# A streaming decoder block: 1 MB weight panels and a seven-slot ring against 2 MB pairs and a ring of four pairs

## Chip, cores and metric

One Trainium2 chip, 8 cores, one launch. The time is device microseconds of the slowest core. Every core runs the same program on its own data.

## What is computed

One layer of a hybrid decoder in float32: gated linear attention and multi-head latent attention side by side, their sum into the residual, and then a SwiGLU. Model width 2048, 256 tokens and 16 meta tokens, hidden width 5632. The part that the change touches is the SwiGLU, and the output projection just ahead of it:

```python
h_res = h_res + merged @ w_out[l]
h2 = rmsnorm(h_res, norm2_g[l])
gu = h2 @ w_gate_up[l]                       # 2048 x 11264
g, u = gu[..., :FF_HIDDEN], gu[..., FF_HIDDEN:]
h_res = h_res + (jax.nn.silu(g) * u) @ w_down[l]     # 5632 x 2048
return h_res[:, N_META:]
```

## The kernel before

**Tiling.** A core owns 64 tokens and, of the last projection, half of the 2048 output columns. There are four chunks of tokens and two halves, so eight cores. All else a core computes for its 64 tokens alone, and so it reads nearly all weights, 277 MB, from memory once.

**The stream.** The weights are cut on the host into panels of 128 partitions x 2048 float32, 1 MB each, 8 KB in a row for each partition. `stream_order` writes out the order by hand: `ORDER[p]` is the name and number of panel p. The last names are `WO` (output projection, 16 panels), `GU` (gate and up, 88 panels, 8 for each of eleven blocks of 1024 columns), `DN` (down, 21 panels) and `END` (the 22nd down panel in four quarters of 256 KB, each for one half of its rows and 512 columns). `P_GU` = 155 is the place of the first gate-and-up panel; in all there are 268.

**The ring.** Panel p goes into slot p mod 7 (`raw`, `RAW` = 7). SyncE alone issues the transfers (`stream`, line 332 on). For panel p it waits until panel p-7 is consumed (the semaphore `used`, which TensorE raises by one after each panel) and, in `landed`, until panel p-4 has landed (`UNDER_WAY` = 4). So up to four panels are under way at a time. Each slot has a semaphore `raw_in` of its own. A separate buffer of one panel, `whi`, lies right behind the slots; it takes the rounded high parts of weights that are split in two (`SPLIT`), the last of which is consumed long before the output projection.

**The work on a panel.** `own_panel` (L1138) waits for the landing and runs one matmul for each of 512 columns and each of the two row tiles in it: 64 stationary columns (the core's tokens), 512 moving ones; the two row tiles go to two halves of the PSUM partitions. The trace shows eight matmul records for a panel, as float32 is done in two passes. An output block of eight panels gathers in two PSUM banks; ScalarE and VectorE fold and scale it into `zs` (L557, L866, L864), and TensorE turns it back with eight transposes (`turn`, L1151), after the second panel of the next block, so `j % 8 == 1`. In the gate-and-up stage ScalarE and VectorE then make SiLU and product into `a`. Ahead of that stage stands the last turning of the output projection, after `GU` panel 0; VectorE adds the residual (L1083) and scales it by the gain (L1086), GpSimd squares it (L389), and after `GU` panel 4 TensorE adds up the squares (`norm2_sums`, L1509). `GU` panel 4 waits for the second half of the scaled input.

**The end.** `DN` uses `own_panel` with `a` as the stationary operand. The four quarters of the last panel have a loop of their own (L1538); ScalarE and VectorE take the result (L831, L1100), and SyncE writes 64 x 1024 out in two transfers (L381).

Of the kernel before, what the change touches and what calls it, by code (L numbers as in the profile page):

```python
# [36 lines left out]
P = 128  # L37
# [3 lines left out]
T = 64  # L41
# [18 lines left out]
FT = FF // P  # L60
# [13 lines left out]
PANEL = 2048  # L74
# [4 lines left out]
def stream_order():  # L79

    def part(name, a, b):
        return [(name, j) for j in range(a, b)]

    order = part("Q", 0, 3) + part("LK", 0, 1) + part("Q", 3, 4)
    beside = part("Q", 4, 8) + part("R", 0, 4)
    for i in range(4):
        order += part("C", i, i + 1) + beside[2 * i:2 * i + 2]
    beside = part("R", 4, 8) + part("CQ", 0, 4) + part("R", 8, 16) + part("ZB", 0, 8)
    for i in range(8):
        order += part("K", i, i + 1) + beside[3 * i:3 * i + 3]  # L90
    order += part("UQ", 0, 6) + part("ZB", 8, 16) + part("ZA", 0, 8)
    for i in range(8):
        order += part("UK", i, i + 1) + part("V", 2 * i, 2 * i + 2)
    order += part("ZA", 8, 16) + part("WA", 0, 16) + part("UV", 0, 4) + part("WB", 0, 16) + part("WO", 0, 16)
    return order + part("GU", 0, 8 * N_FB) + part("DN", 0, FT // 2 - 1) + part("END", 0, 4)


ORDER = stream_order()
AT = {panel: p for p, panel in enumerate(ORDER)}
PANELS = len(ORDER)  # L100

END_PIECES = (1, 3, 0, 2)
WIDTH = {"LK": KT * LK, "UK": PANEL // 2, "END": PANEL // 4}
STREAM = [panel for panel in ORDER if panel[0] not in WIDTH]
# [3 lines left out]
P_WA, P_UV, P_WB, P_WO, P_GU, P_DN = (AT[name, 0] for name in ("WA", "UV", "WB", "WO", "GU", "DN"))  # L108
# [6 lines left out]
END = [AT[name, b - 1] for name, _, b in BLOCKS]  # L115
BLOCK_OF = {(name, j): n for n, (name, a, b) in enumerate(BLOCKS) for j in range(a, b)}
B_Q, B_R, B_CQ, B_R1, B_ZB, B_UQ, B_ZB1, B_ZA, B_V, B_ZA1, B_WA, B_UV, B_WB, B_WO, B_GU, B_DN = (
    BLOCK_OF[panel] for panel in (("Q", 0), ("R", 0), ("CQ", 0), ("R", 8), ("ZB", 0), ("UQ", 0), ("ZB", 8), ("ZA", 0),
                                  ("V", 0), ("ZA", 8), ("WA", 0), ("UV", 0), ("WB", 0), ("WO", 0), ("GU", 0), ("DN", 0)))
# [21 lines left out]
RAW = 7  # L141

UNDER_WAY = 4


TURNED_X = (2, 3, 5, 6)

# [10 lines left out]
def build(nc, x_keys, x_own, lk, uk, last_panel, panels, w2, gains, consts, out):  # L158
    ctx = ExitStack()
    with ctx:  # L160
        named = {}

        def s(name):
            if name not in named:
                named[name] = ctx.enter_context(nc.semaphore(name))
            return named[name]
# [5 lines left out]
        def put(name, shape, dt=F32, at=None):  # L172
            size = -(-4 * int(np.prod(shape[1:])) // 32) * 32
            if at is None:
                at = top[0]
                top[0] += size
            assert BASE + at + size <= nc.sbuf_usable_end, (name, BASE + at + size - nc.sbuf_usable_end)
            return nc.alloc_sbuf_tensor_at(name, list(shape), dt, offset=BASE + at)

        raw = [put(f"raw{k}", [P, PANEL]) for k in range(RAW)]  # L180
        wlo = [put(f"wlo{k}", [P, PANEL], F32R, at=4 * PANEL * k) for k in range(RAW)]
        whi = put("whi", [P, PANEL], F32R)
        ident = put("ident", [P, P])
        ones = put("ones", [P, P])
        ones_r = put("ones_r", [P, 3 * T], F32R)
# [57 lines left out]
        at = put("at", [P, 2, GLA_HEADS * T])  # L243
# [59 lines left out]
        a = put("a", [P, FT, T], at=region + 8192)  # L303
# [6 lines left out]
        psum = ctx.enter_context(nc.psum_tensor("psum", [P, 8, 512], F32))  # L310

        raw_in = [s(f"raw_in{k}") for k in range(RAW)]
        hi_done, lo_done, used = s("hi_done"), s("lo_done"), s("used")
        block = ctx.enter_context(nc.Block())

# [3 lines left out]
        def width(p):  # L319
            return WIDTH.get(ORDER[p][0], PANEL)  # L320

        def landed(engine, p):
            engine.wait_ge(raw_in[p % RAW], 16 * (p // RAW + 1))

        def high_of(p):
            name, j = ORDER[p]
# [4 lines left out]
        @block.sync  # L331
        def _(sp):
            taken_panels = [0]

            def stream(a, b):
                for p in range(a, b):
                    if p >= RAW:
                        sp.wait_ge(used, p - RAW + 1)
                        landed(sp, p - UNDER_WAY)
                    name, j = ORDER[p]  # L340
                    if name == "LK":
                        src = lk
                    elif name == "UK":
                        src = uk[j]
                    elif name == "END":
                        src = last_panel[END_PIECES[j]]
                    else:
                        src = panels[taken_panels[0]]
                        taken_panels[0] += 1
                    sp.dma_start(raw[p % RAW][:, 0:width(p)], src).then_inc(raw_in[p % RAW], 16)  # L350

            def const(t, name):
                sp.dma_start(t, consts[name]).then_inc(s(f"{name}_in"), 16)

            sp.dma_start(gain[:, :], gains).then_inc(s("gain_in"), 16)
            sp.dma_start(x2[:, :, :], x_own).then_inc(s("x2_in"), 16)
            stream(0, 1)
            const(ident[:, :], "ident")
            for half in range(2):
                f = slice(half * (D // 2), (half + 1) * (D // 2))  # L360
                for j, (k0, n) in enumerate(KEY_TILES):
                    if j == 2:
                        sp.wait_ge(s("x_zero"), 1)
                    sp.dma_start(xs[0:n, j, f], x_keys[k0:k0 + n, f]).then_inc(s(f"x_in{j}_{half}"), 16)
                stream(half + 1, half + 2)
            stream(3, 4)
            const(unfold[:, :], "unfold")
            sp.dma_start(w2s[ROPE:LK, :], w2).then_inc(s("w2_in"), 16)
            const(dup[:, :, :], "dup")
            const(cos2[:, :], "cos2")  # L370
            const(sin2[:, :], "sin2")
            stream(4, RAW + 1)
            for rows in (LAST_1, LAST_2):
                sp.dma_start(xs[rows, 2, :], x_keys[2 * P:S, :]).then_inc(s("x_last_in"), 16)
            const(after[:, :], "after")
            const(rot2[:, :], "rot2")
            const(mask[:, :], "mask")
            stream(RAW + 1, PANELS)
            for c in range(2):
                sp.wait_ge(s(f"y_out{c}"), 1)  # L380
                sp.dma_start(out[:, c * 512:(c + 1) * 512], ys[:, c, :]).then_inc(s(f"out_done{c}"), 16)  # L381
            for c in range(2):
                sp.wait_ge(s(f"out_done{c}"), 16)
# [451 lines left out]
        def _(dve):  # L835
# [44 lines left out]
            for j, (_, n) in enumerate(KEY_TILES):  # L880
                last = V.tensor_scalar(diag[0:n, j, 0:n], ident[0:n, 0:n], rt[0:n, j:j + 1], None, ALU.mult)
# [222 lines left out]
        def _(pe):  # L1104
            M = nc.tensor.matmul
# [20 lines left out]
            def own_panel(name, j, stationary, nk=2):  # L1126

                p, n = AT[name, j], BLOCK_OF[name, j]
                _, first, end = BLOCKS[n]
                cols = PANEL // nk  # L1130
                if j == first and n >= 2:
                    pe.wait_ge(s("evac"), n - 1)
                landed(pe, p)
                w = raw[p % RAW][:, :].rearrange("p (k c) -> p k c", k=nk)
                for k in range(0, nk, 2):
                    for c in range(cols // 512):
                        for d in range(2):
                            last = M(psum[d * T:(d + 1) * T, 2 * (n % 2) + c, :], stationary(nk * (j - first) + k + d, c),  # L1138
                                     w[:, k + d, c * 512:(c + 1) * 512], start=j == first and k == 0,
                                     stop=j == end - 1 and k == nk - 2 and name != "DN")  # L1140
                last.then_inc(used, 1)
# [123 lines left out]
            for i in range(8):  # L1265
# [5 lines left out]
                for p in range(AT["K", i], AT["K", i] + 4):  # L1271
                    name, j = ORDER[p]
# [195 lines left out]
            for g in range(4):  # L1468
                p, n = AT["UV", g], BLOCK_OF["UV", g]
# [4 lines left out]
                w = raw[p % RAW][:, :].rearrange("p (k c) -> p k c", k=LT)  # L1474
                for h in range(4):
                    c = slice(h * DVM, (h + 1) * DVM)
                    for k in range(0, LT, 2):
                        for d in range(2):
                            last = M(psum[d * T:(d + 1) * T, 2 * (n % 2) + g % 2, c], c_mix[:, k + d, 4 * g + h, :], w[:, k + d, c],
                                     start=h == 0 and k == 0, stop=h == 3 and k == LT - 2)  # L1480
# [42 lines left out]
            for j in range(FT // 2 - 1):  # L1523
# [7 lines left out]
                if j == 8:  # L1531
                    for t in range(8):
                        c = t % 4
                        M(psum[0:T, 2 * (B_DN % 2) + t // 4, c * P:(c + 1) * P], x2[:, t, :], ident[:, :], start=False, stop=False)
            for q in range(4):
                d, c, p = 1 - q // 2, q % 2, AT["END", q]
                landed(pe, p)
                M(psum[d * T:(d + 1) * T, 2 * (B_DN % 2) + c, :], a[:, FT - 2 + d, :], raw[p % RAW][:, 0:512], start=False,  # L1538
                  stop=True).then_inc(used, 1)


# [110 lines left out]
```

## Time and profile before

| | us |
|---|---|
| median of 3 runs | 857.65 |
| the runs | 854.71, 857.65, 873.64 |
| the profiled execution | 860.43 |
| its span, slowest core (core 4) | 858.6 |
| spans of the eight cores | 845.2 to 858.6 |

The page and all rows below are of core 4, the slowest. A span runs from the first to the last instruction of a core. TensorE's busy time is 684.2 us of the 858.6, VectorE's 148.1, ScalarE's 170.1, GpSimd's 108.0. "idle before, releaser" names what a waiting engine's wait ended with; a DMA there is a landing. The granted clock is a share of 2.4 GHz: 1.00 or 0.50.

### The profile page before, as it was taken

The numbers are of one execution on the slowest core, as the hardware profiler recorded it, in microseconds if no ns is written. First come the engines' busy times: TensorE is split into PE (matmuls) and PEld (weight loads), VectorE is DVE, ScalarE is ACT, GpSimd is POOL, SyncE is SP. The second block draws the span as 40 slices with busy tenths as digits, with TensorE's granted clock in tenths as the row PEclk, the third lists the DMA queues.
The fourth block names the chain that finished last, engine by engine and source line by source line (L and its number), as shares of the span: only waits on it lengthen the run. The fifth ranks groups of instructions, "written<-read, shape, count | busy, mean of one in ns | idle before, by whom it ended". The sixth has DMA issues, their size and how long they took to land.

```text
span 858.6 us, 8831 instructions; the slowest of 8 cores (845.2 to 858.6 us)
## 1 busy us (share of the span) xinstructions
PE 684.2 (80%) x3696; PEld 325.1 (38%) x3696; DVE 148.1 (17%) x198; ACT 170.1 (20%) x274; POOL 108.0 (13%) x117
## 2 busy tenths in 40 slices
PE   3999999999999999998767658666665666676665
PEld 1677657755646664445212115211111111111221
DVE  0545442321112324101011110000000000000000
ACT  1645143334124433331000010000000000000000
POOL 2036300026003447200000000000000000000000
PEclk9899999999899999999999998999999999999999
DMA  8999999999999999999999999999999999999996
GB/s 231 313 333 309 281 321 334 328 332 332 335 328 336 335 334 332 337 336 336 334 331 331 328 332 327 339 322 334 334 327 324 331 331 333 334 326 327 335 335 205
DMA packets 40775, 277.90 MB, mean 324 GB/s; under 512 B 4816, under 2 KB 5584, under 8 KB 8064
## 3 DMA queue, kind: packets, MB, share of 16 engines
q1 hardware_dynamic: 40736, 277.34, 97.8%
q8 instruction: 29, 0.48, 0.2%
q14 instruction: 10, 0.08, 0.0%
HBM read 277.06 MB, written 0.26 MB: 323 GB/s over the span
## 4 chain that ended last, share of the span: by engine, by line
DMA 59%; PE 38%; issue 0%; SPq 0%; POOL 0%; DVE 0%; ACT 0%; DVEq 0%; POOLq 0%; ACTq 0%
DMA raw<-in_panels 58%; PE psum L1138 17%; PE psum L1117 4%; PE psum L1122 3%; PE psum L1118 3%; DMA xs<-in_keys 2%; PE psum L1166 1%; PE psum L1151 1%; PE psum L1448 1%; PE psum L1389 1%; PE psum L1185 1%; PE psum L1305 1%; PE psum L1509 0%; PE psum L1386 0%; PE psum L1449 0%
## 5 line engine op out<-in xcount | busy, mean ns | idle before, releaser
L1138 PE MATMUL psum<-raw,xg 128*64 128x512 f32 x704 | 173.8, 616 | 96.3 <-DMA raw<-in_panels 96.3
L1138 PEld LDWEIGHTS psum<-raw,xg 128*64 128x64 f32 x704 | 47.9, 139 | 213.1 <-DMA raw<-in_panels 135.3
L1138 PE MATMUL psum<-raw,h_own 128*64 128x512 f32 x480 | 114.1, 617 | 11.4 <-DMA raw<-in_panels 11.4
L1138 PEld LDWEIGHTS psum<-raw,h_own 128*64 128x64 f32 x480 | 32.4, 140 | 69.2 <-issue 54.7
L1138 PE MATMUL psum<-raw,a 128*64 128x512 f32 x168 | 42.1, 625 | 20.6 <-DMA raw<-in_panels 20.6
L1117 PE MATMUL psum<-h_hi,whi 128*128 128x272 f32 (+1 forms) x208 | 53.8, 294 | 0.0
L1118 PE MATMUL psum<-h_lo,whi 128*128 128x272 f32 (+1 forms) x208 | 52.5, 287 | 0.0
L866 DVE SCALAR_TENSOR_TENSOR zs<-psum,r2d,zs 64x1024 f32<-64x1024 f32 x11 | 14.0, 1276 | 210.7 <-ACT zs L557 210.7
L557 ACT ACTIVATE zs<-psum,r2d 64x1024 f32<-64x1024 f32 x11 | 12.2, 1111 | 187.6 <-PE psum L1138 187.6
L849 DVE TENSOR_TENSOR wlo<-raw,whi 128x2048 fp32r<-128x2048 f32 (+2 forms) x21 | 39.3, 1870 | 56.9 <-ACT whi L544 56.8
L1138 PE MATMUL psum<-raw,sa 128*64 128x512 f32 x128 | 32.5, 632 | 17.5 <-DMA raw<-in_panels 17.5
L1138 PE MATMUL psum<-raw,om 128*64 128x512 f32 x128 | 32.5, 633 | 16.9 <-DMA raw<-in_panels 16.9
L1117 PEld LDWEIGHTS psum<-h_hi,whi 128*128 128x128 f32 (+1 forms) x208 | 38.4, 185 | 4.9 <-issue 4.0
L864 DVE TENSOR_TENSOR zs<-psum,zs 64x1024 f32<-64x1024 f32 x13 | 15.8, 1216 | 139.8 <-ACT zs L557 139.8
L1118 PEld LDWEIGHTS psum<-h_lo,whi 128*128 128x128 f32 (+1 forms) x208 | 38.5, 185 | 0.0
L544 ACT ACTIVATE whi<-raw 128x2048 fp32r<-128x2048 f32 (+2 forms) x21 | 32.6, 1551 | 20.3 <-PE psum L1122 19.5
L557 ACT ACTIVATE zs<-psum 64x1024 f32<-64x1024 f32 x13 | 13.3, 1021 | 104.3 <-PE psum L1138 100.2
L1138 PEld LDWEIGHTS psum<-raw,a 128*64 128x64 f32 x168 | 11.3, 141 | 49.8 <-DMA raw<-in_panels 33.3
L1138 PE MATMUL psum<-raw,og 128*64 128x512 f32 x128 | 29.9, 601 | 0.0
L1138 PE MATMUL psum<-raw,u 128*64 128x512 f32 x128 | 29.0, 595 | 0.0
L1122 PE MATMUL psum<-h_hi,wlo 128*128 128x272 f32 (+1 forms) x208 | 28.2, 287 | 0.0
L1122 PEld LDWEIGHTS psum<-h_hi,wlo 128*128 128x128 f32 (+1 forms) x208 | 26.8, 185 | 0.0
(229 smaller groups left out, 697.8 us busy)
## 6 DMA issues: line engine op xcount, KB each, us to landing
raw<-in_panels SPq DMA_DIRECT2D x255, 1024.0 KB, 12.5
raw<-in_uk SPq DMA_DIRECT2D x8, 512.0 KB, 9.7
xs<-in_keys SPq DMA_DIRECT2D x4, 512.0 KB, 15.1
raw<-in_end SPq DMA_DIRECT2D x4, 256.0 KB, 5.2
raw<-in_lk SPq DMA_DIRECT2D x1, 640.0 KB, 22.8
x<-in_own SPq DMA_DIRECT2D x1, 512.0 KB, 6.3
xs<-in_keys SPq DMA_DIRECT2D x2, 128.0 KB, 13.5
out<-ys SPq DMA_DIRECT2D x2, 128.0 KB, 2.3
```

Source lines behind the costliest of these rows:

```text
L544: A(high_of(p), raw[p % RAW][:, 0:width(p)], ACT.Copy).then_inc(hi_done, 1)
L557: A(o, psum[T:2 * T, 2 * (n % 2):2 * (n % 2) + banks, :], ACT.Copy, **({} if scale is None else {"scale": scale[T:2 * T, :]})).then_inc(s( ...
L849: V.tensor_tensor(wlo[p % RAW][:, 0:n], raw[p % RAW][:, 0:n], high_of(p).bitcast(F32), ALU.subtract).then_inc(lo_done, 1)
L864: V.tensor_tensor(o, even, o, ALU.add).then_inc(s("evac"), 1)
L866: V.scalar_tensor_tensor(o, even, scale[0:T, :], o, ALU.mult, ALU.add).then_inc(s("evac"), 1)
L1117: M(o, w, rhs_hi[:, k0 + k, :], start=start and k == 0, stop=False)
L1118: M(o, w, rhs_lo[:, k0 + k, :], start=False, stop=False)
L1122: last = M(psum[0:step, KEYS + c, 0:S], lo[:, k, c * step:(c + 1) * step], rhs_hi[:, k0 + k, :], start=False, stop=stop and k == nk - 1)
L1138: last = M(psum[d * T:(d + 1) * T, 2 * (n % 2) + c, :], stationary(nk * (j - first) + k + d, c), w[:, k + d, c * 512:(c + 1) * 512], start ...
L1151: last = TR(psum[:, TURN, t * T:(t + 1) * T], zs[:, t * P:(t + 1) * P], ident[0:T, 0:T])
L1166: last = TR(psum[:, TURNED_X[f % 4], k0:k0 + n], xs[0:n, j, f * P:(f + 1) * P], ident[0:n, 0:n])
L1185: last = M(psum[:, b, 0:S], w2s[ROPE:LK, t * P:(t + 1) * P], lr[ROPE:LK, :], start=True, stop=True)
```

## The change

From the first gate-and-up panel on, two panels come with one transfer. The seven slots and `whi` behind them are seen as one tensor `wide` of eight slots, that is four pairs. A pair's semaphore is `pair_in`. Pair q (panels `P_GU` + 2q and the next) goes into slots (2q + 2) mod 8 and the one behind, so the first pair takes slots 2 and 3. It is issued once the earlier tenants of both slots are consumed (for the first four pairs, whose slots were filled in the order of the old ring, the table `FREED` gives the count) and once panel p-4 has landed, which from the third pair on means the whole pair two ahead. 109 panels are 54 pairs and a single one, the last down panel. The four quarters stay single transfers, with a semaphore each. TensorE waits for a pair's semaphore at each of its panels, and otherwise does the same work in the same order. The rest of the stream, up to the output projection, is as before.

```diff
+SLOTS = 8
+FREED = {0: P_GU - 4, 1: P_GU - 2, 2: P_GU - 1, 3: P_GU}
...
         whi = put("whi", [P, PANEL], F32R)
+        wide = put("wide", [P, SLOTS, PANEL], at=0)
...
+        pair_in = [s(f"pair_in{k}") for k in range(SLOTS // 2)]
...
         def landed(engine, p):
-            engine.wait_ge(raw_in[p % RAW], 16 * (p // RAW + 1))
+            if ORDER[p][0] == "END":
+                engine.wait_ge(s(f"end_in{ORDER[p][1]}"), 16)
+            elif p >= P_GU:
+                q = (p - P_GU) // 2
+                engine.wait_ge(pair_in[q % 4], 16 * (q // 4 + 1))
+            else:
+                engine.wait_ge(raw_in[p % RAW], 16 * (p // RAW + 1))
+
+        def panel(p):
+            if p < P_GU:
+                return raw[p % RAW][:, :]
+            return wide[:, (p - P_GU + 2) % SLOTS, :]
...
-            stream(RAW + 1, PANELS)
+            stream(RAW + 1, P_GU)
+            for p in range(P_GU, AT["END", 0], 2):
+                q, n = (p - P_GU) // 2, min(2, AT["END", 0] - p)
+                sp.wait_ge(used, FREED[q] if q < 4 else p - SLOTS + 2)
+                landed(sp, p - UNDER_WAY)
+                first, t = (2 * q + 2) % SLOTS, STREAM.index(ORDER[p])
+                sp.dma_start(wide[:, first:first + n, :], panels[t:t + n].rearrange("n p c -> p n c")).then_inc(pair_in[q % 4], 16)
+            for j in range(4):
+                p = AT["END", j]
+                sp.wait_ge(used, p - SLOTS + 1)
+                landed(sp, p - UNDER_WAY)
+                sp.dma_start(panel(p)[:, 0:512], last_panel[END_PIECES[j]]).then_inc(s(f"end_in{j}"), 16)
...
-                w = raw[p % RAW][:, :].rearrange("p (k c) -> p k c", k=nk)
+                w = panel(p).rearrange("p (k c) -> p k c", k=nk)
...
-                M(psum[d * T:(d + 1) * T, 2 * (B_DN % 2) + c, :], a[:, FT - 2 + d, :], raw[p % RAW][:, 0:512], start=False,
+                M(psum[d * T:(d + 1) * T, 2 * (B_DN % 2) + c, :], a[:, FT - 2 + d, :], panel(p)[:, 0:512], start=False,
```

SyncE's row at the start of the stage, before: the last two output-projection panels (slots 6 and 0) and the first four gate-and-up ones (slots 1 to 4), each with the semaphores that it waits for.

```order
L350 DMA raw6_55<-in_panels 128x2048 [waits raw_in2,used]
L350 DMA raw0_49<-in_panels 128x2048 [waits raw_in3,used]
L350 DMA raw1_50<-in_panels 128x2048 [waits raw_in4,used]
L350 DMA raw2_51<-in_panels 128x2048 [waits raw_in5,used]
L350 DMA raw3_52<-in_panels 128x2048 [waits raw_in6,used]
L350 DMA raw4_53<-in_panels 128x2048 [waits raw_in0,used]
```

The same place after:

```order
L364 DMA raw6_55<-in_panels 128x2048 [waits raw_in2,used]
L364 DMA raw0_49<-in_panels 128x2048 [waits raw_in3,used]
L398 DMA wide_64<-in_panels 128x2x2048 [waits raw_in4,used]
L398 DMA wide_64<-in_panels 128x2x2048 [waits raw_in6,used]
L398 DMA wide_64<-in_panels 128x2x2048 [waits pair_in0,used]
L398 DMA wide_64<-in_panels 128x2x2048 [waits pair_in1,used]
```

The first pair waits for the landing that the first panel waited for, and it brings the second panel with it. The third pair is the first that waits for a pair.

SyncE's row at the end of the program, before: the last two whole down panels, the four quarters (`in_end`), and the result.

```order
L350 DMA raw3_52<-in_panels 128x2048 [waits raw_in6,used]
L350 DMA raw4_53<-in_panels 128x2048 [waits raw_in0,used]
L350 DMA raw5_54<-in_end 128x512 [waits raw_in1,used]
L350 DMA raw6_55<-in_end 128x512 [waits raw_in2,used]
L350 DMA raw0_49<-in_end 128x512 [waits raw_in3,used]
L350 DMA raw1_50<-in_end 128x512 [waits raw_in4,used]
L381 DMA out<-ys_161 64x512 [waits y_out0]
```

The same place after:

```order
L398 DMA wide_64<-in_panels 128x2x2048 [waits pair_in3,used]
L398 DMA wide_64<-in_panels 128x2048 [waits pair_in0,used]
L403 DMA wide_64<-in_end 128x512 [waits pair_in0,used]
L403 DMA wide_64<-in_end 128x512 [waits pair_in1,used] x2
L403 DMA wide_64<-in_end 128x512 [waits pair_in2,used]
L406 DMA out<-ys_162 64x512 [waits y_out0]
```

The last pair and the single panel stand ahead of the quarters; the second and third quarter now wait for one and the same landing, that of the last pair.

## Rows read from the trace of the kernel before

**Rows 1.** The page: head, busy times, slices of the span, queue.

```profile
span 858.6 us, 8831 instructions; the slowest of 8 cores (845.2 to 858.6 us)
PE 684.2 (80%) x3696; PEld 325.1 (38%) x3696; DVE 148.1 (17%) x198; ACT 170.1 (20%) x274; POOL 108.0 (13%) x117
...
PE   3999999999999999998767658666665666676665
...
DMA  8999999999999999999999999999999999999996
...
q1 hardware_dynamic: 40736, 277.34, 97.8%
```

**Rows 2.** The chain that ended last: the page's shares by engine, then its last pieces (start, us, what).

```profile
DMA 59%; PE 38%; issue 0%; SPq 0%; POOL 0%; DVE 0%; ACT 0%; DVEq 0%; POOLq 0%; ACTq 0%
...
839.53 11.06 DMA raw<-in_panels
850.59 0.14 issue
850.73 1.94 PE psum L1138 x8
```

**Rows 3.** Timeline of TensorE, start of the stage (start, us, instruction xcount [idle before <-releaser]).

```profile
508.89 1.94 PE L1138 MATMUL psum<-raw,xg 128*64 128x512 f32 x8 [1.82 <-DMA raw<-in_panels]
510.76 0.71 PE L1151 MATMUL psum<-ident,zs 64*128 64x64 f32 x8
511.91 1.94 PE L1138 MATMUL psum<-raw,xg 128*64 128x512 f32 x8 [0.44 <-DMA raw<-in_panels]
...
521.97 1.94 PE L1138 MATMUL psum<-raw,xg 128*64 128x512 f32 x8 [1.74 <-DMA raw<-in_panels]
523.70 4.24 PE L1509 MATMUL psum<-ones,x2sq 128*64 128x1 f32 x61
```

**Rows 4.** SyncE's waits from 507 us to the end: total, times, longest.

```profile
SPq L323 <- DMA raw<-in_panels: 302.8, 109, 4.4
...
SPq L350 <- PE psum L1138: 0.5, 2, 0.3
```

**Rows 5.** Transfers from 507 to 842 us: GB/s in 40 slices, mean, queue.

```profile
GB/s 329 327 325 329 337 342 325 316 326 340 332 331 344 331 333 319 328 323 328 318 337 339 332 327 332 340 331 340 329 330 311 337 338 315 337 334 329 342 330 338
DMA packets 15202, 110.79 MB, mean 331 GB/s; under 512 B 1687, under 2 KB 1687, under 8 KB 1687
...
q1 hardware_dynamic: 15191, 110.63, 99.5%
```

**Rows 6.** Timeline of TensorE from 798 us to the end.

```profile
802.56 7.06 PE L1138 MATMUL psum<-raw,a 128*64 128x512 f32 x24 [2.00 <-DMA raw<-in_panels]
...
842.22 1.94 PE L1138 MATMUL psum<-raw,a 128*64 128x512 f32 x8 [0.77 <-DMA raw<-in_panels]
845.70 1.94 PE L1138 MATMUL psum<-raw,a 128*64 128x512 f32 x8 [1.55 <-DMA raw<-in_panels]
848.21 1.94 PE L1138 MATMUL psum<-raw,a 128*64 128x512 f32 x8 [0.57 <-DMA raw<-in_panels]
850.73 1.94 PE L1138 MATMUL psum<-raw,a 128*64 128x512 f32 x8 [0.58 <-DMA raw<-in_panels]
852.50 2.00 PE L1538 MATMUL psum<-raw,a 128*64 128x512 f32 x8
```

**Rows 7.** Windows at the end (busy per engine, then PEclk, DMA share, GB/s).

```profile
844.20:845.20 1.00, 0.00 (x0) 0.00 (x0) 0.00 (x0) 0.00 (x0) 0.00 (x0) 1.00 1.03 426
...
845.70:846.20 0.50, 0.50 (x4) 0.21 (x6) 0.00 (x0) 0.00 (x0) 0.00 (x0) 1.00 0.88 348
846.20:846.70 0.50, 0.50 (x6) 0.21 (x4) 0.00 (x0) 0.00 (x0) 0.00 (x0) 1.00 0.54 209
846.70:847.20 0.50, 0.50 (x6) 0.06 (x2) 0.00 (x0) 0.00 (x0) 0.00 (x0) 1.00 0.49 90
```

**Rows 8.** Issues of the whole run: KB each, median us from issue to landing.

```profile
gain<-in_gains SPq DMA_DIRECT2D x1, 28.0 KB, 1.9
```

**Rows 9.** Window in which every third panel is a half-size one (same columns).

```profile
260.00:300.00 40.00, 40.00 (x251) 25.21 (x250) 10.52 (x18) 18.64 (x33) 17.09 (x15) 1.00 0.99 337
```

**Rows 10.** Windows behind TensorE's longest pause near the end (same columns).

```profile
802.60:806.00 3.40, 3.40 (x8) 0.96 (x10) 0.00 (x0) 0.00 (x0) 0.00 (x0) 0.50 0.99 337
806.00:807.00 1.00, 1.00 (x8) 0.40 (x6) 0.00 (x0) 0.00 (x0) 0.00 (x0) 1.00 1.02 377
```

More of the change, by code:

```diff
@@ L344, in stream @@
                         src = uk[j]
-                    elif name == "END":
-                        src = last_panel[END_PIECES[j]]
                     else:
```

## The prediction

> **What bounds the kernel now.** I read the page first, its busy times and its slices [rows 1]. TensorE is busy for 80% of the span, but the core's DMA queue carries 277 MB and is in use 97.8% of the time, and the chain that ended last is 59% transfers [rows 2]. The reader should see that "PE 80%" is an average: the last slices have PE at 6 tenths and DMA at 9.
>
> The change lies in the last stage, from the first gate-and-up panel to the end. Its first matmul starts at 508.89, the last whole panel's at 850.73 [rows 3, 6]: 341.8 us for 108 steps of one panel, 3.165 us each. SyncE's waits of that stretch [rows 4] say who sets the pace: 302.8 us for landings, 0.5 us for TensorE. So the seven slots are not short here: an eighth slot has nothing to give. In the stage 16 engines are busy 99.5% of the time at 331 GB/s [rows 5]. TensorE takes 1.94 us for a panel that stands alone, and 1.77 us from one panel's start to the next when they run back to back (850.73 to 852.50) [rows 6], so it is idle for 1.2 us of every 3.17.
>
> The trace also shows that the transfer engines themselves could do more. In the closing microseconds, when other cores are at or near their end, this core moves 426 GB/s for a microsecond [rows 7], against 331 in the stage [rows 5]: 22% of what 16 busy engines can carry is lost to waiting somewhere behind them, in memory that others use too.
>
> Last, the times. The profiled execution took 860.43 us, its span 858.6 us, so 1.8 us lie around it. The median of the runs shown is 857.65, that is 2.78 less. The sum below is made against 860.43 and then moved by 2.78.
>
> **The change part by part.**
>
> *Fewer, larger transfers.* 109 panels come in 55 transfers in place of 109, so 54 go. What could each have cost? All queued descriptors follow one another: the queue's share in the stage is 99.5% [rows 5], so every gap between transfers, the idle time of engines included, is at most 0.5% of 342 us, 1.7 us in all. Half as many transfers could give back at most that. I take 0, since what SyncE itself spends on an issue lies beside transfers under way. The Trainium skill's page "DMA: Bandwidth & Descriptors" (Anatomy of one DMA) puts a fixed cost of about 2 us on a DMA; by it 54 fewer would be 108 us less. The measured share of 99.5% leaves no room for that while several are under way, so I don't follow it.
>
> *What is under way.* Before, panel p is asked for when p-4 has landed: three panels are then queued, and four after the issue. After, a pair is asked for when the pair two ahead has landed, so at that moment only one pair, 2 MB, is queued. In other words the even panel of each pair is asked for one panel (3.17 us) later than now; the odd one at the same landing as now. Is 2 MB enough to cover an issue? On average yes: 2 MB last 6.33 us, and the program's first transfer, 28 KB into an empty queue, landed after 1.9 us [rows 8], of which its data are under 0.1, so about 1.8 us pass between an issue and its bytes. With 3 to 3.5 MB under way, in the stretch where half-size panels come among whole ones, share and rate are 0.99 and 337 GB/s [rows 9], as good as anywhere. But 16 engines don't end together. The tail shows it [rows 7]: at 845.7 a panel has landed whole and two whole panels and two small pieces (2.5 MB) are nominally left, yet already 0.5 us later the share falls to 0.54, and 0.49 then: most engines had done their part long before the last one. That is the state in which every pair will now be asked for. From 845.7 to 847.2 the mean share is (0.88+0.54+0.49)/3 = 0.64, so over the 1.8 us of an issue 0.65 us of 16 engines' time may be lost for each pair, 10% of 6.33 us. Against it stands the 22% above: engines that pause leave memory to the others and to the neighbouring core, and these can run at up to 426. Ends: 0 (all made up), and 53 x 0.65 = 34 us (nothing made up). Since 10% is well inside 22%, and the nearest row with less under way [rows 9] shows no loss, I take +1.0 us.
>
> *The ring.* The new waits on consumed panels are for the slots' older tenants, seven and eight panels back. TensorE consumes a panel within 2 us of landing, and the landing wait beside it asks for a pair that is newer. The first four pairs (the table FREED) are the same case: the panels that must be consumed landed at least one panel before. Nothing: SyncE waited 0.5 us for TensorE in the whole stage [rows 4], and at most one panel's step of 3.17 us is taken from the distance that it had.
>
> *The stage's start.* The first panel now counts as landed with the second, so the first matmul moves from 508.89 to 511.91 [rows 3]. Behind it stand the turning of the last output block (510.76 to about 513.7), VectorE's residual and its scaled copy and GpSimd's squares. The second half of the copy is needed at the fifth panel (521.97) and the squares at 523.70 [rows 3], so 3 us are covered by more than 5. The SiLU blocks' turnings come after the second panel of a block, which is the second of a pair, and keep their place. Nothing.
>
> *The end.* This is on the path. Order of the last panels: 19th and 20th down panel as a pair, the 21st alone, then four quarter pieces. Before, they start at 845.70, 848.21, 850.73, and the pieces at 852.50 [rows 6]. After, both of the pair are there at 848.21: the second starts at 849.98, the single one at 851.75 and the pieces at 853.52, since TensorE has no pause left. The last whole panel landed at 850.59 [rows 2], and the four pieces ran without a pause 1.02 us earlier, so they are there as well. So the end moves by 1.02 us. The pieces' own transfers are asked for at landings that exist before, the second of them at 848.2 in place of 845.7, with its turn in the slowest engine only after 851: covered.
>
> *TensorE's clock.* Between pairs TensorE is idle 6.33 - (1.77 + 1.94) = 2.6 us. Now its pauses there are mostly 0.4 to 1.8 us [rows 3, 6]; after the one of 2.00 us, before 802.56, the granted clock was 0.50 (1.2 GHz) from 802.6 to 806.0 and three panels took 7.06 us [rows 6, 10] in place of 2 x 1.77 + 1.94 = 5.48: 1.6 us more. I expect such falls before very many pairs. Within the stage they are covered: 5.3 us and a turning of 0.7 are still under 6.33. At the end they aren't: a pause of 2.3 us stands ahead of the last pair. Ends 0 and 1.6 us (a fall shortens the next pause and so tends to skip a pair); I take half, 0.8.
>
> Sum: 860.43 + 0 + 1.0 + 1.02 + 0.8 = 863.3; less 2.78, 860.5 us.
>
> **The rivals.**
>
> A, engines run dry (slower). Place: the 1.8 us after each pair's landing. For it: the shares of 0.54 and 0.49 in rows 7. Against it: the 22% of reserve. It decides if the pause costs more than others make up; at half made up it is 17 us in place of my 1: 860.5 - 1 + 17 = 876.5 us.
>
> B, the pair's rows lie apart in memory. A pair's source is two blocks of 1 MB, so each engine now hops by 1 MB with every 8 KB in place of reading on. Nothing in the trace shows such a hop. The price is bounded by what the rate does anyway: the lowest slice of the stage is 311 GB/s, the highest 344 [rows 5], against 331. At 311 the stage is 6.4% longer, +22 us: 882.5; at 344, 13 us less. The Trainium skill's page "DMA: Bandwidth & Descriptors" (Latency and other measured facts) warns of large powers of two: 207 in place of 214 GB/s at a pitch of 512 KB, 164 at 2 MB. By it the stage would lose 3% and more, +10 us at least. Its pitch is from partition to partition, which here stays 8 KB.
>
> C, larger transfers run better (faster). For it: 22% are lost somewhere, and a different pattern might lose less. If the stage ran at its best slice of 344 GB/s it would end 13 us sooner: 847.5 us. Against it: descriptors stay at 8 KB, and engines have no gaps that merging could close.
>
> D, TensorE becomes the bound: were the clock to stay at 1.2 GHz, a pair would take 2 x 2 x 1.77 = 7.1 us against 6.33, 0.75 us x 53 = 40 us: 900.5. Against it: rows 10 show the clock back at 1.00 right after a stretch of full work.
>
> **How the numbers follow.** Chances: my forecast 0.72, A 0.11, B 0.06, C 0.08, D 0.03. The time is the forecast's, 860.5. The forecast's own spread is what runs of one kernel differ by (854.7 to 857.7 is shown) and the unsized cost of the pauses, about 855 to 866. The range must hold 8 in 10, so it reaches toward A and C: 851 to 872. A measurement tells about 2% (17 us) from no change: faster than 840.5 is only the far part of C, 0.03; slower than 874.8 takes most of A, B and D and the forecast's tail, 0.10; the rest, 0.87, is within.
>
> **What would show it.** Right: the stage's transfer rate within 1% of 331 GB/s; TensorE starting two panels per landing, idle some 2.5 us between pairs, with many stretches of halved clock; the pieces starting 5.3 us or more after the last pair's landing (4.3 before). Wrong by A: DMA share under 0.97 in the stage with a lower rate. By B: share 1.00 and a rate under 325. By C: a rate over 338. The whole falls if SyncE waits for TensorE for more than a few us in the stage.

## The result: 0.5% slower

In 22 executions of each kernel the changed one takes 1.0052 times as long as the one before (95% interval 1.0036 to 1.0068), that is 3.1 to 5.8 us, 4.5 in the middle. The forecast was 2.9 us more than the median of then, no change within 2%. Every version has executions in which two or more cores end about 20 us later than the rest; ratios leave these executions out (not for e1, e2 and e4, which have no others, and whose 1.021, 1.024 and 1.023 say nothing of the edit), and beside them stands the mean span of the quiet cores, those that are not late, with its standard error.

| us | before | after |
|---|---|---|
| profiled execution | 860.43 | 858.91 |
| its span, slowest core | 858.6 (core 4) | 857.1 (core 2) |
| mean of the eight spans | 851.1 | 852.2 |

The rows below are of core 2 of the changed kernel. The page (busy times, slices, queue):

```profile
span 857.1 us, 8723 instructions; the slowest of 8 cores (844.9 to 857.1 us)
...
PE 701.0 (82%) x3696; PEld 335.4 (39%) x3696; DVE 148.1 (17%) x198; ACT 169.9 (20%) x274; POOL 108.2 (13%) x117
...
PEclk9899999999999999999999989989898989877888
...
q1 hardware_dynamic: 39872, 277.33, 97.6%
...
wide<-in_panels SPq DMA_DIRECT2D x54, 2048.0 KB, 12.5
```

TensorE has 17 us more of busy time for the same 3696 matmuls [rows 1], and the granted clock sinks in the last third. The queue has the same share. Transfers from 507 to 842 us, and SyncE's waits from 507 us on:

```profile
DMA packets 14370, 110.89 MB, mean 331 GB/s; under 512 B 842, under 2 KB 842, under 8 KB 842
...
q1 hardware_dynamic: 14360, 110.74, 99.1%
```

```profile
SPq L332 <- DMA wide<-in_panels: 320.3, 55, 9.3
...
SPq L398 <- PE psum L1163: 0.7, 2, 0.4
```

Against [rows 4, 5]: 331 GB/s in both, 99.1% in place of 99.5, and SyncE waits as before for landings alone. Nothing in the stage's mean tells the two kernels apart. They differ at its two ends. The start, windows (busy per engine, then PEclk, DMA share, GB/s):

```profile
505.00:508.00 3.00, 1.75 (x8) 0.29 (x5) 0.15 (x1) 1.19 (x2) 0.00 (x0) 1.00 1.01 336
508.00:511.50 3.50, 0.00 (x0) 0.02 (x1) 1.06 (x1) 1.12 (x1) 0.00 (x0) 0.64 0.93 323
511.50:515.00 3.50, 3.49 (x8) 0.83 (x8) 0.00 (x0) 0.00 (x0) 0.00 (x0) 0.50 0.78 208
```

Here the deep queue of single panels gives way to pairs, and for 3.5 us the engines run at a share of 0.78. From 507 to 551 us the rate is 318 GB/s, in the kernel before (core 4, last row) 330:

```profile
507.00:551.00 44.00, 33.09 (x190) 14.76 (x192) 4.30 (x5) 5.25 (x7) 1.54 (x1) 0.88 0.97 318
551.00:595.00 44.00, 30.61 (x132) 9.68 (x128) 3.40 (x4) 2.99 (x4) 0.00 (x0) 0.92 1.00 336
...
771.00:815.00 44.00, 33.39 (x119) 9.69 (x116) 1.70 (x2) 1.49 (x2) 0.00 (x0) 0.76 1.00 329
```

```profile
507.00:551.00 44.00, 33.66 (x194) 16.26 (x192) 4.30 (x5) 5.46 (x7) 1.55 (x1) 0.92 1.00 330
```

318 against 330 over 44 us are 1.6 us of transfers. The end, TensorE's timeline:

```profile
831.26 4.43 PE L1163 MATMUL psum<-wide,a 128*64 128x512 f32 x16 [1.96 <-DMA wide<-in_panels]
837.47 4.43 PE L1163 MATMUL psum<-wide,a 128*64 128x512 f32 x16 [1.78 <-DMA wide<-in_panels]
844.21 6.53 PE L1163 MATMUL psum<-wide,a 128*64 128x512 f32 x24 [2.30 <-DMA wide<-in_panels]
850.56 2.33 PE L1563 MATMUL psum<-wide,a 128*64 128x512 f32 x8
```

One piece of 24 matmuls is the last pair and the single panel, run without a pause from 844.21. The quarters start 6.35 us after it; in [rows 6] they start 4.29 us after the 20th panel. A panel takes 2.1 us and the quarters 2.33, not 1.77 and 2.00, as the clock stands at 0.81 (first view below). The transfer engines, meanwhile, had ended closer together than before: between the last two landings of whole panels, at 844.2 and 846.6, their share is 0.73 and then 0.94 (second and third row).

```profile
806.00:850.00 44.00, 34.25 (x134) 12.26 (x136) 0.00 (x0) 0.00 (x0) 0.00 (x0) 0.81 0.95 323
...
844.20:845.20 1.00, 0.99 (x4) 0.38 (x6) 0.00 (x0) 0.00 (x0) 0.00 (x0) 0.81 0.73 279
845.20:846.60 1.40, 1.40 (x8) 0.49 (x6) 0.00 (x0) 0.00 (x0) 0.00 (x0) 0.81 0.94 291
846.60:849.20 2.60, 2.60 (x12) 0.82 (x10) 0.00 (x0) 0.00 (x0) 0.00 (x0) 0.81 0.59 196
```

In the kernel before it is 0.33 there. That is its lowest core; the other seven have 0.49 to 0.63, and those of the changed kernel 0.75 to 1.00.

```profile
848.20:850.60 2.40, 1.94 (x8) 0.48 (x8) 0.00 (x0) 0.00 (x0) 0.00 (x0) 1.00 0.33 128
```

**A measure for the end.** Spans differ by 13 us among the cores of one execution, so an effect of 2 us is read better inside a core: the time from the landing of the last whole panel (its last of 16 completions) to the end of the span, the *end stretch*. Means over the eight cores of each profiled execution:

| kernel | end stretch, us | the last whole panel landed at, us |
|---|---|---|
| before | 8.05 | 843.1 |
| after | 10.04 | 842.2 |

The end stretch is 2.0 us longer, and the stream ends no later (0.9 us sooner).

### The profile page after: what moved, and what is told of

The parts are those of the page before. It is cut to its first block, busy times and chain, and to the rows that moved or that the text cites. A ratio compares the mean times of both kernels' runs of the same rounds, so it can differ in the third digit from the quotient of the medians.

```text
span 857.1 us, 8723 instructions; the slowest of 8 cores (844.9 to 857.1 us)
## 1 busy us (share of the span) xinstructions
PE 701.0 (82%) x3696; PEld 335.4 (39%) x3696; DVE 148.1 (17%) x198; ACT 169.9 (20%) x274; POOL 108.2 (13%) x117
## 4 chain that ended last, share of the span: by engine, by line
DMA 62%; PE 36%; SPq 0%; issue 0%; DVE 0%; ACT 0%; DVEq 0%; ACTq 0%
DMA wide<-in_panels 38%; DMA raw<-in_panels 22%; PE psum L1163 16%; PE psum L1142 4%; PE psum L1147 4%; PE psum L1143 4%; DMA xs<-in_keys 2%; PE psum L1191 1%; PE psum L1176 1%; PE psum L1330 1%; PE psum L1278 1%; PE psum L1210 1%; PE psum L1331 0%; PE psum L1332 0%; PE psum L1352 0%
## 5 line engine op out<-in xcount | busy, mean ns | idle before, releaser
L1163 PE MATMUL psum<-wide,xg 128*64 128x512 f32 x704 | 189.4, 687 | 79.0 <-DMA wide<-in_panels 79.0
L1163 PEld LDWEIGHTS psum<-wide,xg 128*64 128x64 f32 x704 | 56.8, 155 | 200.9 <-issue 108.5
L1163 PE MATMUL psum<-raw,h_own 128*64 128x512 f32 x480 | 113.0, 612 | 10.7 <-DMA raw<-in_panels 10.7
L1163 PE MATMUL psum<-wide,a 128*64 128x512 f32 x168 | 47.9, 722 | 15.1 <-DMA wide<-in_panels 15.1
L1163 PEld LDWEIGHTS psum<-wide,a 128*64 128x64 f32 x168 | 14.5, 158 | 46.5 <-issue 26.0
```

## The experiments

The theory (T1 in the texts): the transfers cost the same, the end costs 2 us because TensorE gets the last two panels at once and at a lower clock, and the start may cost 1 to 2 us. Rivals: large transfers run slower or faster (T2), a short queue costs all through the stage (T3), the lowered clock has nothing to do with pauses (T4). The first four ran on one chip, the next four on a second, the last two on a third.

**e1: two transfers in place of one, at the same moment**

```diff
-                sp.dma_start(wide[:, first:first + n, :], panels[t:t + n].rearrange("n p c -> p n c")).then_inc(pair_in[q % 4], 16)
+                for i in range(n):
+                    sp.dma_start(wide[:, first + i, :], panels[t + i]).then_inc(one_in[(p + i - P_GU) % SLOTS], 16)
```

SyncE waits for both panels of the pair two ahead, TensorE for one panel.

> As the changed kernel, but each pair comes as two transfers of 1 MB issued one behind the other at the pair's moment, each with its own semaphore, and TensorE takes each panel as it lands. Theory T1 (the change costs at the two ends of the stage: TensorE gets the last two panels of the pair at once, and the transfer engines pause once when the deep queue gives way to pairs): the cost of the end goes, that of the start stays: +1 to +2 us on the kernel before, ratio 1.001 to 1.002. Rival T2 (transfers of 2 MB themselves run slower): ratio 1.000. Rival T3 (asking for two panels at one moment, with only 2 MB queued then, costs all through the stage): ratio 1.005 as in the changed kernel.

The end stretch is 8.05 us, as before. The quiet cores, 34 of them, take 840.1 +- 0.3 us, against 840.3 +- 0.3 for the kernel before on this chip. T3 falls: asking for two panels at one moment costs nothing measurable, under 1 us. T1's one or two us of the start aren't seen either. With single panels the clock stayed up too, at 0.99 or 1.00 in the stage on all eight cores (core 7):

```profile
551.00:820.00 269.00, 176.06 (x792) 50.44 (x790) 15.72 (x19) 13.85 (x19) 0.00 (x0) 1.00 1.00 340
```

**e2: TensorE takes panels in pairs, nothing else**

```diff
                 landed(pe, p)
+                if p >= P_GU and (p - P_GU) % 2 == 0 and p + 1 < AT["END", 0]:
+                    landed(pe, p + 1)
```

> The kernel before with its transfers of 1 MB, seven slots and four under way; alone TensorE waits, at the first panel of each pair of the last stage, for the second one as well. T1: the end is later by 1.0 us at full clock and up to 2.5 us at the lower clocks of the changed kernel, ratio 1.002 to 1.003, and the granted clock falls between pairs as in the changed kernel. T2 and T3 (the transfers or the queue): ratio 1.000.

End stretch 9.53 us, 1.5 more than before, though every transfer is as before. Core 6 of it, a quiet one that ended at 843.5, TensorE's timeline:

```profile
824.13 3.65 PE L1140 MATMUL psum<-raw,a 128*64 128x512 f32 x16 [2.17 <-DMA raw<-in_panels]
830.60 6.89 PE L1140 MATMUL psum<-raw,a 128*64 128x512 f32 x24 [2.82 <-DMA raw<-in_panels]
837.32 1.94 PE L1540 MATMUL psum<-raw,a 128*64 128x512 f32 x8
```

After a pause of 2.82 us three panels take 6.89 us in place of 5.48: the clock had fallen. The granted clock of the stage is 0.84 to 0.90 on all eight cores, 0.98 to 0.99 before. The stage of this core, then of the kernel before (core 4):

```profile
551.00:820.00 269.00, 199.50 (x792) 70.04 (x794) 16.77 (x20) 13.84 (x19) 0.00 (x0) 0.85 1.00 340
```

```profile
551.00:820.00 269.00, 173.79 (x772) 50.18 (x768) 17.00 (x20) 14.95 (x20) 0.00 (x0) 0.99 1.00 330
```

The clock fell to 0.50 there 10 to 16 times on each core, as against 13 to 16 times in the changed kernel, 1 to 3 times in the kernel before and 0 to 2 times in e1. So these falls come with taking panels in pairs, not with the large transfers. On six of the eight cores a third level, 0.81, adds to them; the last section comes back to it. The quiet cores' mean is 841.0 +- 0.4, 0.7 more than before: of T1's sign, and no proof by itself.

**e3 and e10: the changed kernel with single transfers for its last five whole panels**

```diff
+ONES = P_GU + 104
...
-            for p in range(P_GU, AT["END", 0], 2):
+            for p in range(P_GU, ONES, 2):
...
+            for p in range(ONES, AT["END", 0]):
+                sp.wait_ge(used, p - SLOTS + 1)
+                landed(sp, p - UNDER_WAY)
+                sp.dma_start(panel(p), panels[STREAM.index(ORDER[p])]).then_inc(s(f"one_in{p - ONES}"), 16)
```

> The changed kernel with its last five whole down panels as single transfers again, so that TensorE takes them one by one. T1: 2 to 3 us less than the changed kernel, ratio 1.002 to 1.003. T2 and T3: as the changed kernel within 1 us, ratio 1.004 to 1.005.

Ratio 0.9991 (0.9962 to 1.0020), from two executions of this kernel; quiet cores 840.0 +- 0.3, against 840.3 +- 0.3 before; end stretch 8.07 us. Nothing is seen of the changed kernel's loss, though 52 of the 54 pairs are still there. Core 6 of it, TensorE's timeline:

```profile
829.05 1.94 PE L1170 MATMUL psum<-wide,a 128*64 128x512 f32 x8 [0.98 <-DMA wide<-in_panels]
832.03 1.94 PE L1170 MATMUL psum<-wide,a 128*64 128x512 f32 x8 [1.05 <-DMA wide<-in_panels]
834.63 1.94 PE L1170 MATMUL psum<-wide,a 128*64 128x512 f32 x8 [0.66 <-DMA wide<-in_panels]
836.41 1.98 PE L1570 MATMUL psum<-wide,a 128*64 128x512 f32 x8
```

The last whole panel starts at once with its landing, 8.0 us ahead of the end (842.6), at full clock. I had expected 1.002 to 1.003 for the cost of the start; it is nearer to none. On the third chip:

> The changed kernel with its last five whole down panels as single transfers, once more: is it faster than the kernel before? T1: the same within 1 us, ratio 0.998 to 1.001, since nothing but the end distinguishes the two; T2 (large transfers give something back that the end hid): ratio under 0.998.

Quiet cores 851.3 +- 0.5 (38), before 850.7 +- 0.4 (62); end stretch 8.33 us. It doesn't beat the kernel before on either chip, so T2 with a gain falls as well.

**e4 and e5: single panels, but three or two under way**

```diff
-                        landed(sp, p - UNDER_WAY)
+                        landed(sp, p - (3 if p >= P_GU else UNDER_WAY))
```

(e5 with 2 in place of 3.)

> The kernel before with at most three panels under way, not four, from the first gate-and-up panel on; nothing else. T3: a shorter queue costs, ratio 1.002 to 1.006. T1: the stage's rate stays at 331 GB/s, ratio 0.998 to 1.001, with the 16 engines closer together at the end (DMA share over 0.65 between the last two whole panels).

Quiet cores 840.7 +- 0.4 against 840.3 +- 0.3; end stretch 8.3 us. Three under way, 2 MB queued when the next is asked for, is as good as four within the error. The engines do end closer together, as T1 said: between the last two whole panels their share is 0.69 to 0.94 on the eight cores, in the kernel before 0.33 to 0.63.

> The kernel before with at most two panels of 1 MB under way from the first gate-and-up panel on, so that 1 MB is queued at the moment of an issue, half of what pairs leave. It puts a price on a queue that is too short. T1: it costs here (at most 1.8 us of 3.17 for each panel): DMA share of the stage 0.85 to 0.97, rate 300 to 328 GB/s, ratio 1.005 to 1.03; so the pairs' 2 MB are just enough. T3: a loss of over 5%, ratio over 1.03, since with pairs a part of it is seen already.

Ratio 1.0536 (1.0450 to 1.0622), 2.4 points more than T1's upper end and past T3's 1.03. The share is in the stated band (0.93 to 0.96 on the eight cores), the rate lies across its lower edge of 300 (296 to 305 GB/s). The slowest core, the stage:

```profile
551.00:820.00 269.00, 165.46 (x680) 45.88 (x680) 16.57 (x19) 14.57 (x19) 0.00 (x0) 0.94 0.93 296
```

This is the edge that rival A was about. With 1 MB queued at the issue the engines do run dry, and the rate falls to some 300 GB/s; with 2 MB it is 334 (e8, below). T3 named this size of loss for the case that pairs already show a part of it; e1, e4 and e8 don't bear that out, so I underrated how steep the edge is, and the pairs are still on its safe side.

**e6: each partition's row of a pair in one piece of 16 KB**

```diff
+                    sp.dma_start(wide[:, first:first + 2, :].rearrange("p n c -> p (n c)"), pairs[q]).then_inc(pair_in[q % 4], 16)
```

The host lays a pair's two panels side by side.

> The changed kernel with the pair's two panels side by side in memory, so that each partition's row is one of 16 KB in place of two of 8 KB that lie 1 MB apart. T1: the same as the changed kernel within 1 us. T2 (the hop of 1 MB, or the size of a piece, matters): 3 us or more away from the changed kernel, and the stage's rate over 335 GB/s.

**e7: three pairs under way**

```diff
-                landed(sp, p - UNDER_WAY)
+                landed(sp, p - (6 if q >= 4 else UNDER_WAY))
```

> The changed kernel with three pairs under way in place of two (4 MB queued at the moment of an issue). T1: as the changed kernel within 1 us. T3: back to the kernel before plus the end, 2 us or more less than the changed kernel, and a DMA share closer to 1.

**e8: the changed kernel beside them**

> The changed kernel once more, beside the kernel before on this chip. T1 (the end: 2 us, as TensorE gets the last pair at once): ratio 1.002 to 1.004, and from the last whole panel's landing to the core's end some 2 us more than before. T3 (the queue costs all through the stage): ratio 1.005 or more, with that stretch as before.

| | ratio | quiet cores, us | end stretch, us | stage on the slowest core |
|---|---|---|---|---|
| before | | 850.0 +- 0.2 | | |
| e8, changed | 1.0035 (0.9990 to 1.0081) | 852.6 +- 0.4 | 9.80 | share 0.99, 334 GB/s |
| e6, rows of 16 KB | 1.0040 (0.9996 to 1.0083) | 851.4 +- 0.5 | 9.37 | share 1.00, 334 GB/s |
| e7, three pairs | 1.0010 (0.9969 to 1.0052) | 852.4 +- 0.4 | 10.82 | share 1.00, 334 GB/s |

The stage (551 to 820 us) on the slowest core of e6, then of e7:

```profile
551.00:820.00 269.00, 188.09 (x782) 60.90 (x780) 17.01 (x20) 14.96 (x20) 0.00 (x0) 0.90 1.00 334
```

```profile
551.00:820.00 269.00, 207.62 (x776) 65.55 (x778) 17.00 (x20) 14.95 (x20) 0.00 (x0) 0.78 1.00 334
```

The same 334 GB/s with a hop of 1 MB and without one (rival B, and T2), and with half as much again under way (rival A, and T3). The ratios alone wouldn't part these three; the rates and quiet cores do to 1 or 2 us. The quiet means hang on where one cuts off: with cores up to 858 us those of e6 and e8 are 850.7 and 851.9, with cores up to 866 us 852.0 and 852.8. Quiet cores of the changed kernel are about 2.5 +- 0.5 us later than before; its end stretch is 1.75 us longer.

**e9: TensorE's pauses filled**

```diff
                 own_panel("DN", j, lambda k, c: a[:, k, :])
+                if j % 2 and j < 19:
+                    for c in range(2):
+                        for d in range(2):
+                            M(psum[d * T:(d + 1) * T, MISC, :], x2[:, d, :], x2[:, 8 * c:8 * c + 8, :], start=True, stop=True)
```

> The changed kernel with one panel's worth of idle matmuls on the residual (written to a PSUM bank that nothing reads any more) after every second down panel but the last pair, so that TensorE's pause ahead of each down pair shrinks from some 2.3 us to some 0.6. It parts the two terms of the end. T1 with both terms (handing over two panels at once, 1.0 us; a lowered clock, the rest): from the last whole panel's landing to the end 9.1 us as the mean of the cores, against 8.05 before and 10.0 with the change; the clock is back at 1.00 in the down panels. Rival T4 (the lowered clock has nothing to do with the pauses): 10.0 us as in the changed kernel, with the clock as low as there.

Ratio 1.0058 (1.0039 to 1.0076), end stretch 11.29 us: a miss for T1. The cores fell into three kinds. Core 0, windows and timeline:

```profile
795.00:845.00 50.00, 46.24 (x214) 21.44 (x211) 0.00 (x0) 0.00 (x0) 0.00 (x0) 0.97 0.97 325
```

```profile
837.36 1.89 PE L1557 MATMUL psum<-x 128*64 128x512 f32 x8
839.93 5.37 PE L1163 MATMUL psum<-wide,a 128*64 128x512 f32 x24 [0.69 <-DMA wide<-in_panels]
845.14 1.94 PE L1567 MATMUL psum<-wide,a 128*64 128x512 f32 x8
```

Core 1 of the same execution, its last pair and single panel:

```profile
836.86 7.07 PE L1163 MATMUL psum<-wide,a 128*64 128x512 f32 x24 [2.08 <-DMA wide<-in_panels]
```

Core 2:

```profile
795.00:845.00 50.00, 50.00 (x202) 25.36 (x200) 0.00 (x0) 0.00 (x0) 0.00 (x0) 0.81 1.00 331
```

```profile
842.97 2.48 PE L1557 MATMUL psum<-x 128*64 128x512 f32 x8
845.07 6.68 PE L1163 MATMUL psum<-wide,a 128*64 128x512 f32 x24
851.38 2.48 PE L1567 MATMUL psum<-wide,a 128*64 128x512 f32 x8
```

On core 0 the clock stays up, the three last panels take 5.37 us, and the end stretch is 8.9 us; core 7 is alike at the end, with 8.4. On cores 1 and 6 a pause of 2.1 and 2.0 us was left ahead of the last pair, the clock fell to 0.50 behind it, and the end stretch is 10.6 us. On cores 2 to 5 the clock is 0.81 although TensorE has no pause at all; three panels' work per pair then takes all of 6.3 us, TensorE itself becomes late, and the end stretch is 11.7 to 14.7 us. So the filling made the falls to 0.50 fewer (0 to 2 on a core in its last 72 us, 1 to 4 in the changed kernel) and didn't end them, and the level of 0.81 doesn't need pauses: T4 holds for that level.

**The end stretch by granted clock.** Five profiled executions take pairs and fill nothing: the changed kernel, e2, e6, e7 and e8. Their forty cores, sorted by the granted clock from the last pair's landing until 4.5 us before the end:

| granted clock | cores | end stretch, us | mean |
|---|---|---|---|
| 1.00 | 15 | 8.1 to 9.0 | 8.8 |
| 0.81 (on one core at first 1.00) | 13 | 9.7 to 11.1 | 10.3 |
| 1.00, with a fall to 0.50 | 7 | 9.3 to 10.7 | 10.3 |
| 0.81, with a fall to 0.50 | 5 | 11.3 to 11.8 | 11.6 |

In the kernel before all eight cores have 8.0 or 8.1 us, at 1.00. So two panels at once cost 0.8 us at full clock, and a lowered clock 1.5 us more, of either kind.

## Why the forecast came out

- **What bounds the stage** (landings): right. SyncE waited 0.7 us for TensorE, the rate is 331 in both, and e6, e7 and e8 give 334 for three kinds of large transfer.
- **Fewer, larger transfers: 0.** Right within 1 us, by e1 (same moments, two transfers), e3 and e10 (52 large transfers, no cost, no gain).
- **What is under way: +1.0 us.** The mechanism is real but ends short of this kernel: at 1 MB queued it costs 5.4% (e5), at 2 MB nothing that the quiet cores of e1 and e4 would show. I had read the loss from the tail, where most engines are far ahead of the slowest. That lead is no lost time while the stage runs, as the measured rates say. Nor is it the state in which pairs are asked for: the 16 completions of one transfer lie 2.0 to 2.9 us apart in the changed kernel (means of each core, 551 to 820 us) and 5.5 to 6.1 us in the kernel before. The term should have been 0.
- **The ring: nothing.** Right.
- **The stage's start: nothing.** The 3 us of TensorE were covered, as said. But I looked at the computing engines only: the transfer engines pause there, 1.6 us of transfers. That too is not seen at the other end: the last whole panel lands no later (842.2 against 843.1), and e3, which has the same start, loses nothing.
- **The end, two panels at once: +1.02.** Right, a little high: 0.8 as the mean of fifteen cores whose clock stayed up.
- **The clock: +0.8.** The sign is right, and so are the falls to 0.50 (e2: a pause of 2.82 us, then 6.89 us for three panels). Not foreseen was a level of 0.81 that held for 38 to 139 us on six cores of the profiled execution, and which makes each panel 2.1 us. Both terms together were given as 1.8 us; the end stretch grew by 2.0, 1.75 when repeated (e8, against the profile of before) and 1.5 in e2. With 0.8 for two panels at once that leaves 0.7 to 1.2 for the clock.
- **The sum.** 2.9 us forecast, 3.1 to 5.8 measured. That the forecast comes so near is in part luck: it holds 1.0 us that was not there, and has no term for what is told next. The mean of the cores moves by 2.5 +- 0.5 (second chip), of which the end explains 1.75 to 2.0. The time is that of the slowest of eight, and the end stretch now also differs from core to core, 8.1 to 11.4 us where it was 8.0 or 8.1. On the second chip the later core of each quiet pair moves by 3.1 us (854.5 against 851.4) where the mean moves by 2.5. That a slowest-of-eight moves by more than the mean is argued from this spread, not shown. What is left up to 4.5 us stays open, as does what switches the 0.81 on. It goes with the clock: in the 22 executions of the changed kernel the 32 quiet cores with a mean granted clock under 0.92 end at 856.2 us on average, the 45 with 0.94 or more at 851.6. How much of that comes about ahead of the end stretch isn't shown.

Of the rivals, A (engines dry at 2 MB), B (the hop), C (a better rate) and D (TensorE the bound) did not come. TensorE became the bound only in e9, with a panel's work more for each pair, on the cores at 0.81.

## What to carry to other kernels

Where transfers bound a stage and the engines show a share near 1.00, joining transfers gives nothing; what it changes is when the consumer gets its data, and at the end of the program that is on the path. Join them in the middle of a stream and hand the last few over one by one. Look at how much is queued at the moment of the next issue, not at the most that is under way: here 2 MB were enough and 1 MB cost 5%.

## What was not expected of the hardware

- Between its two levels the granted clock has a third here, 0.81. In the last stage the traces show it only where TensorE takes panels in pairs, and there not on every core: on none of e3's eight cores, on six of the changed kernel's, and on each of e10's for 135 to 157 us, of which on two cores most lies ahead of the stage. Elsewhere it doesn't need pairs. In e1 it held cores 0 to 5 from 237 to 399 us and left cores 6 and 7 alone (core 0, then core 7):

```profile
237.00:399.00 162.00, 162.00 (x775) 84.47 (x772) 30.66 (x53) 54.13 (x106) 49.07 (x53) 0.81 0.91 303
```

```profile
237.00:399.00 162.00, 161.27 (x986) 89.01 (x983) 35.96 (x57) 57.91 (x111) 48.95 (x53) 1.00 1.00 336
```

- There TensorE is busy all the time, and the six cores ended at 855 to 861 us, the two at 840. All eight cores of e4 and two of e2 (858 to 863 us) had the same stretch. So this level seems to cost some 20 us where TensorE is the bound, and only the end where landings are. The trace of the kernel before doesn't have it, but 14 of its 308 quiet cores in the executions beside the experiments have a mean granted clock of 0.93 to 0.96, all others 0.975 or more; 161 us at 0.81 would lower the mean by 0.036 (an estimate, 161 x 0.19 / 858).
- The Trainium skill's page "TensorE: Matmul & The Clock Gate" (Part 1: The HAM clock gate) tells of a limiter that takes a whole die to 13/16 of the clock. 13/16 is 0.81, the level seen, but in these traces pairs of cores share it and not the die: in e1 cores 4 and 5 have it and 6 and 7 of the same die don't, and in e9, from 795 to 845 us, cores 2 and 3 stand at 0.81 and cores 0 and 1 at 0.97.
- Pauses of 2.0 to 2.8 us between stretches of some 4 us of matmuls were followed by falls to 0.50, several in each 100 us, though not each of them was.
- Single panels with four under way leave some of the 16 engines far behind: between the last two whole panels the share is 0.33 to 0.63. It is 0.69 to 0.94 with three under way (e4), 0.77 to 0.99 with two and two asked for at once (e1) and 0.75 to 1.00 with pairs, so it goes by how much is under way and not by the size of a transfer. This evenness bought no time.
